# A fused hybrid encoder layer on eight cores: the last block of V by chunks, the attention product in other PSUM banks, and a new order of evictions and splits

**Profiler page.** The page is one execution under the profiler, slowest core; times in us unless marked ns, Lnnn a source line. Parts: engine busy times, 40 slices in busy tenths (PEclk is TensorE's granted clock), DMA queues, the critical chain, the costliest instruction groups (busy, mean ns, idle before and its releaser), DMA issues.

```text
span 465.1 us, 6224 instructions; the slowest of 8 cores (461.2 to 465.1 us)
## 1 busy us (share of the span) xinstructions
PE 413.6 (89%) x2416; PEld 359.3 (77%) x2416; DVE 303.8 (65%) x413; ACT 253.7 (55%) x361; POOL 22.5 (5%) x40
## 2 busy tenths in 40 slices
PE   1989689977999999999999999879877999979994
PEld 0868569865878788898989889779877788758883
DVE  2478789746484834445547454696996889458992
ACT  3382567625364632332536353768765698539962
POOL 1000001111101010101010000010000000000000
PEclk9999969988999999999999999989998999989998
DMA  7997039775171710100405241799999999999801
GB/s 225 335 332 264 4 101 260 276 183 146 32 206 39 198 51 6 27 30 12 135 6 148 85 108 37 219 293 312 332 333 336 319 320 333 343 315 331 279 0 45
DMA packets 25740, 85.53 MB, mean 184 GB/s; under 512 B 4784, under 2 KB 4784, under 8 KB 25712
## 3 DMA queue, kind: packets, MB, share of 16 engines
q1 hardware_dynamic: 22608, 81.57, 55.7%
q0 software_dynamic: 2960, 3.57, 3.1%
q10 hardware_dynamic: 144, 0.00, 0.0%
HBM read 84.50 MB, written 0.57 MB: 183 GB/s over the span
## 4 chain that ended last, share of the span: by engine, by line
PE 61%; DVE 17%; ACT 8%; DMA 7%; issue 4%; SPq 2%; ACTq 0%; DVEq 0%
PE lin_ps L1111 18%; PE lin_ps L1100 10%; PE s_ps L1215 10%; PE lin_ps L1137 9%; DMA w_raw<-in_weights 7%; DVE w_lo L787 5%; ACT w_hi L657 4%; PE s_ps L1159 3%; PE s_ps L1199 2%; PE lin_ps L1046 2%; PE s_ps L1007 2%; PE tp_ps L1007 2%; DVE w_lo_end L787 1%; DVE w_lo_own L787 1%; PE lin_ps L1199 1%
## 5 line engine op out<-in xcount | busy, mean ns | idle before, releaser
L787 DVE TENSOR_TENSOR w_lo<-w_raw,w_hi 128x1024 fp32r<-128x1024 f32 x81 | 97.1, 1221 | 39.2 <-ACT w_hi L657 38.8
L657 ACT ACTIVATE w_hi<-w_raw 128x1024 fp32r<-128x1024 f32 x81 | 83.7, 1052 | 21.9 <-DMA w_raw<-in_weights 11.4
L1111 PE MATMUL lin_ps<-h_lo,w_hi 128*128 128x512 f32 x128 | 50.9, 398 | 0.0
L1111 PE MATMUL lin_ps<-h_hi,w_lo 128*128 128x512 f32 x128 | 50.0, 390 | 0.0
L1111 PE MATMUL lin_ps<-h_hi,w_hi 128*128 128x512 f32 x128 | 49.8, 389 | 0.0
L705 ACT ACTIVATE k_hi<-k_raw 128x512 fp32r<-128x512 f32 x16 | 10.1, 632 | 56.0 <-DVE k_raw L867 56.0
L1100 PE MATMUL lin_ps<-w_lo,h_hi 128*128 128x256 f32 x128 | 36.6, 286 | 0.0
L1100 PE MATMUL lin_ps<-w_hi,h_hi 128*128 128x256 f32 x128 | 36.2, 283 | 0.0
L1100 PE MATMUL lin_ps<-w_hi,h_lo 128*128 128x256 f32 x128 | 36.2, 283 | 0.0
L1137 PE MATMUL lin_ps<-w_lo,h_hi 128*128 128x256 f32 x96 | 28.5, 297 | 4.7 <-DVE gate_a L910 2.8
L722 ACT ACTIVATE probs<-s_ps,neg_max 128x1024 f32<-128x1024 f32 x16 | 17.9, 1118 | 21.9 <-DVE neg_max L921 11.7
(11 more groups left out here) (312 smaller groups left out, 1038.7 us busy)
## 6 DMA issues: line engine op xcount, KB each, us to landing
w_raw<-in_weights SPq DMA_DIRECT2D x90, 512.0 KB, 7.2
w_raw_map<-in_weights SPq DMA_DIRECT2D x12, 512.0 KB, 17.4
x_raw<-in_x_t SPq DMA_DIRECT2D x8, 512.0 KB, 15.8
x_tok<-in_x SPq DMA_DIRECT2D x8, 512.0 KB, 18.7
w_raw_end<-in_weights SPq DMA_DIRECT2D x8, 512.0 KB, 17.6
w_raw_own<-in_weights SPq DMA_DIRECT2D x8, 512.0 KB, 16.6
scale_bc<-in_weights SPq DMA_DIRECT2D x4, 512.0 KB, 15.9
probs<-in_weights SPq DMA_DIRECT2D x4, 512.0 KB, 16.7
```

The source lines that it names most:

```text
L657: act.activation(unit(u, 0), raw_unit(u), ACT.Copy).then_inc(w_hi_ready, 1)
L787: dve.tensor_tensor(unit(u, 1), raw_unit(u), f32(unit(u, 0)), ALU.subtract).then_inc(w_lo_ready, 1)
L1111: ins = pe.matmul(lin_bank(item), unit(units[0], w)[:, cols(k, P)], h_t[x][:, k, cols(half, HALF)], start=(k, w, x) == (0, 0, 1), stop=(k, ...
```

**Starting point.**

| what | value |
|---|---|
| median of the runs | 467.14 us |
| lowest, highest run | 466.64, 480.05 us |
| profiled execution | 467.13 us, span of its slowest core 465.1 us |
| spans of the eight cores | 461.2 to 465.1 us |
| PE busy | 413.6 us (89%), 2416 matmuls |
| DVE busy | 303.8 us (65%) |
| ACT busy | 253.7 us (55%) |
| DMA | 85.53 MB, mean 184 GB/s |

**Computes.**

```python
h = rms_norm(x, ln_mix_g)                                # x: (1024, 1024) f32
q, k, v, u, gate_logits = split(h @ w_in)                # 1024 columns each, the gates 2048
s = q k^T / 8 + t5_bias, masked by chunks of 64          # 8 heads, two maps each, head dim 64
a = softmax(s[0]) - lam * softmax(s[1])
o = rms_norm(a @ v, subln_g) * (1 - lambda_init)         # 8 heads x 128
y_attn = o @ w_proj_attn
z = causal_window_mean(u, (2, 4, 8, 16)) - u             # four groups of 256 channels
y_pool = (z @ w_pool_grp * pool_scale) @ w_proj_pool
x = x + (sigmoid(ga) * y_attn + sigmoid(gp) * y_pool) @ w_out
x = x + relu(rms_norm(x, ln_mlp_g) @ w_mlp_up) ** 2 @ w_mlp_down
return rms_norm(x, ln_final_g)
```

**Patch.** Block 7 of V is computed chunk by chunk too (`VY.k`), in the eighth bank, the one that also took the row factors' first and second parts; `V.0.7` loses its own matmuls. All eight blocks of V are evicted right after, ahead of the pooling windows 2 and 3 and of the row copies 1 and 2, and the eviction's high and low parts are no longer paired. `AV.h` moves from the scores' fourth bank into the two banks of the transposes and takes turns with them, so the second half of `S` no longer waits for the output of the head before. The bias product comes before `u.1`'s eviction, K of head 0 before `u.2`, and every eviction, low part and split of the plan is placed anew, in all four stages. `diag` and `pool_bc` move to other tiles, and window 3's operand is put where window 0's was. The count of matmuls and of bytes stays as it was.

```diff
 START = """
-    h.0 w VX.0 h.1 h.2 w VX.1 h.3 h.4 w VX.2 norm.0 norm.1 rstd.0 R.0 h.5 VX.3 h.6 w VX.4 h.7 row.0 win VX.5 norm.2 norm.3 d.0 l.d.0
-    norm.4 VX.6 norm.5 d.1 l.d.1 norm.6 norm.7 rstd.1 w w d.2 l.d.2 VX.7 R.1 V.0.0 e.V.0.0 l.V.0.0 V.0.1 e.V.0.1 l.V.0.1 V.0.2 e.V.0.2
-    l.V.0.2 V.0.3 e.V.0.3 l.V.0.3 V.0.4 e.V.0.4 l.V.0.4 V.0.5 e.V.0.5 l.V.0.5 V.0.6 e.V.0.6 l.V.0.6 row.1 d.3 l.d.3 w V.0.7 e.V.0.7
-    l.V.0.7 w R.2 w lin.u.0 e.lin.u.0 w row.2 bias e.bias w w lin.u.1 e.lin.u.1 w w lin.u.2 e.lin.u.2 w w lin.u.3 e.lin.u.3 w tp.z.0
-    e.tp.z.0 l.tp.z.0 w K.0.0 e.K.0.0 l.K.0.0 tp.z.1 e.tp.z.1 l.tp.z.1 w lin.q.0 e.lin.q.0 w K.0.1 e.K.0.1 w l.K.0.1 lin.map.0
-    e.lin.map.0 lin.map.1 e.lin.map.1 w w lin.q.1 e.lin.q.1 w lin.map.2 e.lin.map.2 lin.map.3 e.lin.map.3 w tp.q.0 e.tp.q.0 l.tp.q.0
-    lambda
+    h.0 w VX.0 h.1 h.2 w VX.1 h.3 h.4 VX.2 norm.0 norm.1 R.0 rstd.0 h.5 w VX.3 VY.0 h.6 VY.1 VX.4 VY.2 VY.3 row.0 h.7 win VX.5 norm.2
+    norm.3 norm.4 w d.0 VX.6 VY.4 l.d.0 VY.5 norm.5 norm.6 d.1 l.d.1 w norm.7 w w VX.7 VY.6 rstd.1 VY.7 V.0.0 V.0.1 e.V.0.0 V.0.2 V.0.3
+    V.0.4 V.0.5 V.0.6 e.V.0.1 e.V.0.2 l.V.0.0 l.V.0.1 V.0.7 e.V.0.3 l.V.0.2 l.V.0.3 e.V.0.4 e.V.0.5 l.V.0.4 e.V.0.6 l.V.0.5 w l.V.0.6
+    e.V.0.7 l.V.0.7 lin.u.0 w w lin.u.1 w row.1 bias e.lin.u.0 e.bias R.1 e.lin.u.1 d.2 R.2 row.2 K.0.0 w d.3 e.K.0.0 l.d.2 l.K.0.0
+    K.0.1 l.d.3 w e.K.0.1 w w w lin.u.2 e.lin.u.2 lin.u.3 e.lin.u.3 tp.z.0 e.tp.z.0 lin.q.0 l.tp.z.0 w w e.lin.q.0 w tp.z.1 lin.map.0
+    lin.q.1 e.tp.z.1 e.lin.map.0 w l.tp.z.1 w w lin.map.1 e.lin.map.1 e.lin.q.1 w dots lin.map.2 tp.q.0 e.tp.q.0 l.tp.q.0 l.K.0.1
+    e.lin.map.2 w tp.map.0 lambda e.tp.map.0 lin.map.3 w e.lin.map.3
 """
 ATTENTION = """
-    S.0 e.S.0 exp.0.1 exp.0.0 tp.map.0 e.tp.map.0 l.tp.map.0 K.1.0 e.K.1.0 l.K.1.0 diff.0 tp.map.1 e.tp.map.1 l.tp.map.1 K.1.1 e.K.1.1
-    w l.K.1.1 PT.0 e.PT.0 l.PT.0 w lin.q.2 e.lin.q.2 w w lin.q.3 e.lin.q.3 w AV.0 e.AV.0 sq.0 S.1 e.S.1 exp.1.1 exp.1.0 tp.q.1 e.tp.q.1
-    l.tp.q.1 K.2.0 e.K.2.0 l.K.2.0 diff.1 K.2.1 e.K.2.1 w l.K.2.1 PT.1 e.PT.1 l.PT.1 w lin.gp.0 e.lin.gp.0 w w lin.gp.1 e.lin.gp.1 w
-    AV.1 e.AV.1 sq.1 S.2 e.S.2 exp.2.1 exp.2.0 K.3.0 e.K.3.0 l.K.3.0 diff.2 K.3.1 e.K.3.1 w l.K.3.1 PT.2 e.PT.2 l.PT.2 V.2.0 e.V.2.0
...
+    S.0 e.S.0 exp.0.1 exp.0.0 l.tp.map.0 K.1.0 e.K.1.0 l.K.1.0 diff.0 tp.map.1 e.tp.map.1 l.tp.map.1 K.1.1 e.K.1.1 w PT.0 e.PT.0 l.PT.0
+    lin.q.2 w e.lin.q.2 w w lin.q.3 e.lin.q.3 l.K.1.1 w AV.0 e.AV.0 tp.q.1 S.1 e.S.1 exp.1.1 e.tp.q.1 exp.1.0 l.tp.q.1 K.2.0 e.K.2.0
+    diff.1 l.K.2.0 K.2.1 e.K.2.1 w sq.0 l.K.2.1 PT.1 e.PT.1 lin.gp.0 w l.PT.1 lin.gp.1 e.lin.gp.0 w w w AV.1 e.lin.gp.1 e.AV.1 S.2 sq.1
+    e.S.2 exp.2.1 exp.2.0 K.3.0 e.K.3.0 l.K.3.0 K.3.1 diff.2 e.K.3.1 l.K.3.1 PT.2 w e.PT.2 l.PT.2 V.2.0 e.V.2.0 l.V.2.0 V.2.1 e.V.2.1
+    l.V.2.1 V.2.2 e.V.2.2 l.V.2.2 AV.2 e.AV.2 sq.2 S.3 e.S.3 exp.3.1 exp.3.0 K.4.0 diff.3 e.K.4.0 K.4.1 l.K.4.0 w e.K.4.1 l.K.4.1 PT.3
...
-VX_BANKS = (0, 1, "t0", "s0", "s1", "s2", "s3")
-VX_LAST = ("V", 0, TB - 1)
+VX_BANKS = (0, 1, "t0", "s0", "s1", "s2", "s3", "t1")
...
-        if kind == "tp":
+        if kind in ("tp", "AV"):
...
+        elif kind == "VY":
+            new, ends = 0, item[1] % 2 == 1
         elif item[:2] == ("V", 0):
-            new, ends = 0, item == VX_LAST
+            new, ends = 0, False
...
+            with ExitStack() as rows:
+                diag = sb("diag", [P, TB, P], scope=rows)
...
-        pool_bc = o_tok
+        pool_bc = stage
         z_tok = map_tok = gate_a
-        diag = gate_a.rearrange("p (t n) -> p t n", t=TB)
         ones = o_part
         d_t = [[pool_t[:, 0], pool_t[:, 1]], [pt_hi_t[:, :, :], pt_lo_t[:, :, :]]] + \
-            [[flat.rearrange("p (k n) -> p k n", k=KC) for flat in pair]
-             for pair in ((w_lo_gates[:, 1], w_lo_gates[:, 2]), (k_hi[:, :], k_lo[:, :]))]
+            [[w_lo_gates[:, i].rearrange("p (k n) -> p k n", k=KC) for i in (1, 2)], [pool_t[:, 0], pool_t[:, 1]]]
...
+        def av_bank(h):
+            return tp_ps[:, TURN[("AV", h)] % 2]
+
+        def wait_turn(eng, r):
+
+            if r < 2:
+                eng.wait_ge(pack_in, 16)
+                eng.wait_ge(row_copied, len(ROWS))
+                return
+            before = next(item for item in TURN if TURN[item] == r - 2)
+            if before[0] == "AV":
+                eng.wait_ge(o_ready, before[1] + 1)
+            else:
+                eng.wait_ge(tp_lo, turned_by(before))
+
+        def turned_by(item):
+
+            return [i[1:] for i in PLAN if i[:2] == ("l", "tp")].index(item) + 1
...
+                    if g == GROUPS - 1:
+                        act.wait_ge(lin_full, LIN[("lin", "u", 0)] + 1)
...
                     dve.wait_ge(bias_mm, 1)
-                    dve.wait_ge(pack_in, 16)
                     dve.tensor_copy(bias_sb, bias_ps).then_inc(bias_copied, 1)
                     dve.tensor_scalar(bias_past, bias_ps, past[0:HEADS, 1:2], None, ALU.add).then_inc(bias_copied, 1)
+                elif kind == "dots":
...
-                elif bank == 3:
-                    pe.wait_ge(o_ready, HEADS)
-                elif bank == 2:
+                elif bank >= 2:
                     pe.wait_ge(exp_ready, 2 * HEADS - 1)
...
-                elif item == VX_LAST:
-                    wait_bank(item)
-                    for k in range(KC):
-                        for x, w in PASSES:
-                            ins = pe.matmul(lin_bank(item), h_t[x][:, k, cols(TB - 1, P)], unit(units[k // 2], w)[:, cols(k % 2, HALF)],
-                                            start=(k, x, w) == (0, 0, 1), stop=(k, x) == (KC - 1, 1))
-                        if k % 2 and k < KC - 1:
-                            ins.then_inc(unit_done, 1)
-                    ins.then_inc(lin_full, 1)
+                elif kind == "VY":
+
+                    k = item[1]
+                    if k == 0:
+                        pe.wait_ge(row_copied, 1)
+                    for x, w in PASSES:
+                        ins = pe.matmul(lin_bank(("V", 0, TB - 1)), h_t[x][:, k, cols(TB - 1, P)], unit(units[0], w)[:, cols(k % 2, HALF)],
+                                        start=(k, x, w) == (0, 0, 1), stop=(k, x) == (KC - 1, 1))
+                    if k == KC - 1:
+                        ins.then_inc(lin_full, 1)
+                    elif k % 2:
+                        ins.then_inc(unit_done, 1)
                 elif kind == "R":
                     n = item[1]
                     pe.wait_ge(diag_ready, 1 if n == 0 else 2)
                     if n == 0:
                         pe.wait_ge(ones_set, 1)
-                    elif n == 1:
-                        pe.wait_ge(row_copied, 1)
                     else:
-                        wait_freed(pe, ("V", 0, 2))
+                        wait_freed(pe, ("V", 0, TB - 1 if n == 1 else 2))
...
-                    outputs = sum(i[0] == "AV" for i in PLAN[:PLAN.index(item)])
                     for half in range(2):
                         pe.wait_ge(k_ready, 2 * h + half + 1)
 
-                        if half:
-                            pe.wait_ge(o_ready if outputs else bias_copied, outputs or 2)
+                        if half and h == 0:
+                            pe.wait_ge(bias_copied, 2)
...
-                    scored = sum(i[0] == "S" for i in PLAN[:PLAN.index(item)])
-                    pe.wait_ge(exp_ready, 2 * scored - 1)
-
-                    if h:
-                        pe.wait_ge(o_ready, h)
+                    wait_turn(pe, TURN[item])
...
-                        pe.matmul(av_ps[:, 0:2 * P], pt[0][:, k], v_tok[:, k, h % 4].rearrange("p a n -> p (a n)"),
+                        pe.matmul(av_bank(h)[:, 0:2 * P], pt[0][:, k], v_tok[:, k, h % 4].rearrange("p a n -> p (a n)"),
                                   start=n == 0, stop=False)
-                        ins = pe.matmul(av_ps[:, 0:P], pt[1][:, k], v_tok[:, k, h % 4, 0], start=False, stop=n == KC - 1)
+                        ins = pe.matmul(av_bank(h)[:, 0:P], pt[1][:, k], v_tok[:, k, h % 4, 0], start=False, stop=n == KC - 1)
```

More of the change, by code:

```diff
@@ L105 @@
[L105 to L112, removed]
@@ new lines @@
+    V.3.1 e.V.3.1 l.V.3.0 AV.4 S.5 e.AV.4 l.V.3.1 sq.4 e.S.5 exp.5.1 exp.5.0 K.6.0 e.K.6.0 diff.5 K.6.1 e.K.6.1 w PT.5 e.PT.5 l.PT.5 w
+    l.K.6.0 lin.gp.2 e.lin.gp.2 w l.K.6.1 w lin.gp.3 e.lin.gp.3 w V.3.2 e.V.3.2 AV.5 l.V.3.2 e.AV.5 V.3.3 e.V.3.3 S.6 l.V.3.3 e.S.6
+    exp.6.1 K.7.0 e.K.7.0 exp.6.0 sq.5 lin.ga.0 gates.gp diff.6 w e.lin.ga.0 w l.K.7.0 K.7.1 w e.K.7.1 PT.6 l.K.7.1 e.PT.6 l.PT.6 V.3.4
+    e.V.3.4 l.V.3.4 o_norm.0.4 V.3.5 e.V.3.5 l.V.3.5 V.3.6 e.V.3.6 l.V.3.6 w V.3.7 e.V.3.7 AV.6 l.V.3.7 w e.AV.6 sq.6 S.7 e.S.7 w
@@ L115 @@
+    exp.7.1 w exp.7.0 lin.ga.1 diff.7 e.lin.ga.1 w lin.ga.2 w e.lin.ga.2 lin.ga.3 w w PT.7 e.PT.7 lin.pp.0 l.PT.7 e.lin.ga.3 w w
+    gates.ga tp.o.0 e.lin.pp.0 e.tp.o.0 w l.tp.o.0 w lin.pp.1 o_norm.4.7 AV.7 e.lin.pp.1 e.AV.7 w lin.pp.2 w e.lin.pp.2 sq.7
 """
 MERGE = """
```

(42 more changed lines are left out.)

19 lines of the change are left out of this document (6 added, 13 removed).

**Predicted.** TensorE was taken to bound the kernel where the change acts. From 467.1 us, 9.2 (pause at block 7), 3 (scores' and pooling map's waits) and 0.5 (merge and MLP) were subtracted: about 454.5 us, range 447 to 461.

**Outcome.** Run time went down by 5.2%.

The changed kernel takes 442.4 us (median of 4 runs, 440.99 to 444.72), against 466.6 to 467.1 us before. The ratio is 0.948, 95% interval 0.9401 to 0.9559, so 24.3 us of 467 are gone (20.6 to 28.0). That is beyond the low end of the predicted range, 447 us. All times here leave out executions in which one die ran at a lower clock than the other, and what is read from the trace of one run, the MLP's order alone, leaves out two such cores.

A forecast was written before the change was run, and what follows sets the result against it.

The forecast's parts named there:

- The pause at block 7: TensorE's wait for block 0's bank, 6.1 us, and block 7's matmuls at the lower clock, 3.1 us, both go: 9.2 us.
- The scores' waits and the pooling map's wait: Scores waiting for the evicted output, 2.6 us, go; first pooling map's 2.8 us is halved: about 4 us, 3 counted.
- The second wait: First pooling map's wait on TensorE, 2.8 us, shortened by the new order, by estimate by half.
- little is won in them. I count nothing to 1 us: Merge and MLP run with the DMA share at 1.00, so little is won there: nothing to 1 us.
- move forward: Merge and MLP start loading as attention frees buffers, so they shift earlier with what comes before; no separate size.
- The rival, 461 us: Windows 2 and 3 delay u's products; 7 of 9.2 us return, plus merge waits: 461 us; within 2%, chance 0.25.

**Why the prediction went right in direction and fell short in size.**

The kernel was forecast at 454.5 us, between 447 and 461, and took 442.4 us. The main cause of the measured outcome: TensorE no longer stands at places where VectorE or ScalarE, which take their steps in order, held back a result that it needed. Three parts, each measured alone against 467 us, make up four fifths of the 24.3 us: the first stage 10.4 us, the bank of the attention product 3.3 us, the order of the MLP 6.1 us. The order of attention and merge, put back in the changed kernel, costs 3 to 4 us, with intervals that overlap. No work left any engine (DVE busy 303.8 and 303.6 us). About three tenths of the gain is busy time of TensorE, 7.0 us less for the same 2416 matmuls, the larger part of it by the clock, whose granted mean rose from 0.968 to 0.978.

**The pause at block 7.** The prediction took 9.2 us for it: 6.1 us of waiting and 3.1 us of matmuls at the lower clock. Right, in cause and size. The first stage's new order and bank alone brought 10.4 us (8.8 to 12.0), in which a share of the wait after the pooling map lies too. With both causes of the pause put back in the changed kernel, block 7 in block 0's bank and pooling window 2 ahead of V's evictions, the kernel took 452.3 us, 10 us more than the changed one.

**Which part of the change cures it.** The prediction named block 7's matmuls among the other chunks and the early evictions of V together. The spreading is not needed as far as the runs show: with all of block 7's chunks at the end, still in the eighth bank, two executions took 440.4 and 446.8 us, and the last matmul ended within 0.2 us of the changed kernel's. Bank and early eviction each suffice for most of it: 444.6 us with the bank alone, 443.5 us with the early evictions alone.

**The scores' waits and the pooling map's wait, 3 us together.** The scores' part was right: the attention product in the banks of the transposes, alone, brought 3.3 us, against 2.6 us of waits. The second wait, 2.8 us, was read loosely: what stood there in the kernel before was the product of q behind the first pooling map, for the bank that the map's eviction frees. After the change the wait is gone from there, but 0.6 and 0.7 us of waits at the maps and 2.1 us more of the first scores' wait for q stand close behind it on the profiled core. This share was not run apart.

**The step that failed: "little is won in them. I count nothing to 1 us", said of the merge and the MLP.** It went from the DMA share, 1.00 from 320 us on, to the belief that nothing but the weights' arrival counts there. The MLP's new order alone took 6.1 us off (4.7 to 7.4), although its last unit of weights landed at 442 us as before: the cores ended 14.1 us after it instead of 21.4 us, and 13.6 us after it in the changed kernel (medians over the cores). In the trace of before, a unit of weights that had landed at 389.1 us was split only at 402 us, because ScalarE stood 5.25 us at the square of one block of the up product, whose buffer a later transpose of TensorE had to free. TensorE then waited 3.2 us for the low part of the transposed block and took 7.3 us for a block of the down product that takes 5.75 us at the full clock. A second part of the same step is the order of attention and merge: the prediction had no term for it in the attention stage and nothing to 1 us in the merge, and put back it costs 3 to 4 us, with intervals that overlap. The Trainium skill, PSUM — Partial Sum Buffer, section Engine vs sequencer instructions, says that the queues of ScalarE and VectorE are strictly first in, first out; the trace agrees, with 5.25 us in which landed weights lay behind one waiting square. The Trainium skill, Perfetto Trace Analysis, section Identifying the Most-Contended Engine, warns that with 16 DMA engines their occupancy is misleading; the share of 1.00 on both sides of a 6.1 us gain agrees with that.

**That earlier stages "move forward" what follows.** Right: with the first stage's change alone, the gain stood at 13.4 us at the first scores and 13.8 us at the last matmul, and the last unit of weights landed 13 us earlier. But it is not so everywhere. With the steps of head 7, the last one, back in the old order, its transposes ended 5.3 us later and the whole kernel took 443.4 us, within the noise of the changed one: in the changed kernel the merge's splits wait for their weights (1.9 and 0.8 us for two units on one core), and TensorE waits there.

**The rival, 461 us,** feared that pooling windows 2 and 3, now behind V, would bring the pause back at the pooling products that need them. It did not come: the third of these products waited 0.2 us and the fourth 0.3 us on the profiled core, with 11.3 us of K's matmuls ahead of them. That the place of K is what saved them was only argued.

Open: which step of the attention and merge order holds its share, and how much that share is, as the intervals overlap. With head 7 alone in the old order the up product's block 5 ended as early as in the changed kernel; with both stages in the old order it ended 4.0 us later, which suggests that the merge's new order has a part in it.

**What to carry to other kernels.**

A busy share of 1.00 on the DMA engines doesn't say that TensorE waits for data. Compare when a transfer landed with when the engine that consumes it first touched it, here 13 us later, and the last landing with the end of the kernel. Where data lies waiting, look at what the engine stands at, and put the waiting step behind the work that is ready. Then price a pause of TensorE with the slower matmuls behind it, 1.6 us after 3.2 us here and 3.1 us after 6.1 us, and before counting a gain look whether the next stage waits for something else anyway.
